# Two-layer hybrid decoder step: prompt tiles merged during the attention, a new tile order around the LayerNorms, and another grouping of the experts

### What is the reference?

```python
for layer in range(2):
    qa, ka, va, qb, kb, vb = project(x, w_in[layer])          # 1024 -> 6 x 512
    oa = dilated_mixture(...)          # softmax attention, 8 heads of 64
    ob = stick_breaking(...)           # 8 heads of 64; samples read paged caches
    mix = concat(rms_norm(oa, g_a), rms_norm(ob, g_b)) @ w_o[layer]
    x = layer_norm(alpha * x + mix)
    if layer == 0:
        f = swiglu(x, w_gate, w_up, w_down)                   # 2816 wide
    else:
        gates = top-2-of-8 softmax of x @ w_router
        f = sum over e of gates[e] * swiglu(x, we_gate[e], we_up[e], we_down[e])  # 3584 wide
    x = layer_norm(alpha * x + f)
```

### What was edited?

- The RMSNorm of prompt tiles 0 and 1 runs at unit 11 of phase 3 and their transposes stand at the end of phase 3, ahead of the last `select`; for that the last eight prompt heads are laid closer together, ending at unit 9. Only the sample tile is left for after the list, and the `w_o` products of tile 0 stand around its transpose.
- `w_o` goes tile 0, tile 2, tile 1, and so do the LayerNorms ("mix" and "ffn") and the last `w_down` chunks.
- In layer 0 the gate and up products of the first two feature tiles are made in two pieces: the columns of token tile 0, then, once all is there, the other 160 columns. In layer 1 the first projections are the K and V chunks of tile 0, then of tile 1; the chunks of `w_in` are loaded in a matching order, to other slots.
- The accumulator of the experts begins with `ALPHA * x` in place of zeros, so the last LayerNorm needs no product and sum of its own, and works on the accumulator.
- `SETS` goes from (0, 7), (1, 6, 3), (2, 5, 4), in blocks (2,1), (3,1,1), (2,1,1), to (0, 7, 6), (1, 5, 4), (2, 3), in blocks (2,1,1), (3,1,1), (2,1). The third expert's blocks are gathered one step later.

```diff
@@ -49,7 +49,7 @@
 CAP = (2, 3, 2, 1, 1, 1, 1, 1)
-SETS = ((0, 7), (1, 6, 3), (2, 5, 4))
+SETS = ((0, 7, 6), (1, 5, 4), (2, 3))
 BLOCK_LIST = [(pos, k) for some in SETS for pos in some for k in range(CAP[pos])]
@@ -143,10 +143,10 @@
-PROJ_SLOTS = ((2, 3, 4, 5, 6, 0), (0, 6, 1, 2, 3, 4))
+PROJ_SLOTS = ((2, 3, 4, 5, 6, 0), (1, 0, 6, 3, 2, 4))
 WO_SLOTS = ((6, 1), (3, 5))
 CYCLE = ((2, 3, 4, 5, 0, 6, 1), (0, 6, 1, 2, 4, 3, 5))
-UNIT_SLOTS = ((1, 2, 3, 4, 5), (5, 0, 6, 1, 2))
+UNIT_SLOTS = ((1, 2, 3, 4, 5), (5, 1, 0, 6, 2))
 WORK_SLOTS = ((5, 6, 0), (2, 3, 4))
@@ -156,8 +156,10 @@
 KV_CHUNKS = (1, 2, 4, 5)
-PROJ_STEPS = [(c, n) for c in range(5) for n in range(T - 1 if c in KV_CHUNKS else FPC)]
+PROJ_ORDER = (1, 2, 0, 4, 3, 5)
+PROJ_STEPS = [(1, 0), (2, 0), (1, 1), (2, 1)] + [(c, n) for c in (0, 4, 3) for n in range(T - 1 if c in KV_CHUNKS else FPC)]
 PROJ_STEPS += [("sample", None)] + [(5, n) for n in range(T - 1)]
+TILE_ORDER = (0, 2, 1)
 PROJ_UNITS = len(PROJ_STEPS)
@@ -182,9 +184,10 @@
 HEAD_PLACES = {"score": [(0, 1), (0, 3), (0, 6), (0, 9), (0, 12), (1, 8), (1, 11), (2, 7)] +
-               [(2, 10), (2, 12), (3, 1), (3, 3), (3, 5), (3, 7), (3, 9), (3, 11)],
+               [(2, 9), (2, 11), (3, 0), (3, 1), (3, 3), (3, 4), (3, 6), (3, 7)],
                "probs": [(0, 4), (0, 7), (0, 10), (1, 0), (1, 3), (1, 11), (2, 1), (2, 10)] +
-               [(2, 12), (3, 1), (3, 3), (3, 5), (3, 7), (3, 9), (3, 11), (3, 12)]}
+               [(2, 12), (3, 0), (3, 2), (3, 3), (3, 5), (3, 6), (3, 8), (3, 9)]}
+RMS_PLACE = (3, 11)
@@ -206,13 +209,18 @@
                 steps.append(("weigh", phase - 1))
+            if (phase, n) == RMS_PLACE:
+                steps += [("rms", t) for t in range(T - 1)]
         if phase < 2:
                 steps += [("turn", 1, 0), ("turn", 1, 1)]
+            if phase == 3:
+                steps += [("merge", t) for t in range(T - 1)]
             steps.append(("select", g))
-    return steps + [("sum", turned)]
+    assert turned is None
+    return steps
...
@@ -302,7 +310,7 @@
         first = MOE_STEPS.index((some, some[0], 0))
-        places = [(first + 5, b) for pos in some[2:] for b in blocks_of(pos)]
+        places = [(first + 6, b) for pos in some[2:] for b in blocks_of(pos)]
         if i:
...
@@ -683,7 +691,7 @@
                 if L == 1:
-                    for c in range(6):
+                    for c in PROJ_ORDER:
                         load(names[L, "proj", c])
...
@@ -1046,21 +1065,29 @@
                         value_unit(step[1], step[2])
+                    elif step[0] == "merge":
+                        src_tok = o_or_acc
+                        pe.wait_ge(rms_scaled, T * L + step[1] + 1)
+                        rows_to_feature(units + UNIT_AT[step], step[1])
                     elif step[0] == "select":
                         select(step[1])
+
+                w_o = [None, None]
+
+                def w_o_rows(t, c):
+                    w_o[c] = w = arrived(pe, (L, "wo", c))
+                    b = bank(2 + 2 * t + c)
+                    for k in range(KD):
+                        last = pe.matmul(b, qT[:, k, t * P:t * P + P], w[:, k, :], start=k == 0, stop=k == KD - 1)
+                    last.then_inc(wo_done, 1)
+
+                pe.wait_ge(tp_free, units + UNIT_AT["merge", 0] + 2)
+                w_o_rows(0, 0)
+                pe.wait_ge(rms_scaled, T * L + T)
+                rows_to_feature(tp_at[L, "merge"], T - 1)
+                w_o_rows(0, 1)
+                pe.wait_ge(tp_free, tp_at[L, "mix"])
                 pe.wait_ge(d_ocopied, OUTS * (L + 1))
-
-                src_tok = o_or_acc
-                token_to_feature(tp_at[L, "merge"], [lambda t: pe.wait_ge(rms_scaled, T * L + t + 1)] * T)
-
-                pe.wait_ge(tp_free, tp_at[L, "mix"])
-                w_o = [arrived(pe, (L, "wo", c)) for c in range(2)]
-                for t in range(T - 1):
-                    for c, w in enumerate(w_o):
-                        b = bank(2 + 2 * t + c)
-                        for k in range(KD):
-                            last = pe.matmul(b, qT[:, k, t * P:t * P + P], w[:, k, :], start=k == 0, stop=k == KD - 1)
-                        last.then_inc(wo_done, 1)
                 for k in range(KD // 2):
@@ -1068,23 +1095,38 @@
                 last.then_inc(wo_done, 1)
+                for c in range(2):
+                    w_o_rows(1, c)
                 src_tok = x_tok
-                token_to_feature(tp_at[L, "mix"], [lambda t: pe.wait_ge(ln_done, 2 * T * L + t + 1)] * T)
-                pe.wait_ge(tp_free, tp_at[L, "mix"] + 6)
-                pe.wait_ge(wo_added, 6 * (L + 1))
+                for i in range(2):
+                    normed_tile(L, "mix", 2 * T * L, i)
+                if L == 1:
+                    normed_tile(L, "mix", 2 * T * L, 2)
+                    pe.wait_ge(tp_free, tp_at[L, "mix"] + 6)
+                    pe.wait_ge(wo_added, 6 * (L + 1))
                 if L == 0:
+                    def gate_and_up(f, weights, cols):
+                        for a, w in enumerate(weights):
+                            j = f % FPC
+                            for k in range(KD):
+                                last = pe.matmul(bank(2 + 2 * (f % 2) + a)[:, cols], w[:, k, j * P:(j + 1) * P],
+                                                 xTv[:, k, cols], start=k == 0, stop=k == KD - 1)
+                            if cols.stop == TOK:
+                                last.then_inc(gu_done, 1)
+
+                    pe.wait_ge(tp_free, tp_at[L, "mix"] + 2)
+                    for f in range(2):
+                        pe.wait_ge(wo_added, 2 if f == 0 else 6)
+                        gate_and_up(f, [arrived(pe, (L, x, 0)) for x in "gu"], slice(0, P))
+                    normed_tile(L, "mix", 2 * T * L, 2)
+                    pe.wait_ge(tp_free, tp_at[L, "mix"] + 6)
                     for c, m in DENSE_CHUNKS:
-                        wg, wu = arrived(pe, (L, "g", c)), arrived(pe, (L, "u", c))
-                        for j in range(m):
-                            f = FPC * c + j
+                        weights = [arrived(pe, (L, x, c)) for x in "gu"]
+                        for f in range(FPC * c, FPC * c + m):
                             if f >= 2:
                                 pe.wait_ge(gu_free, f - 1)
-                            for a, w in enumerate((wg, wu)):
-                                for k in range(KD):
-                                    last = pe.matmul(bank(2 + 2 * (f % 2) + a)[:, 0:TOK], w[:, k, j * P:(j + 1) * P],
-                                                     xTv[:, k, :], start=k == 0, stop=k == KD - 1)
-                                last.then_inc(gu_done, 1)
+                            gate_and_up(f, weights, slice(P if f < 2 else 0, TOK))
                     pe.wait_ge(gu_free, DENSE_F)
@@ -1111,12 +1153,11 @@
                     rest = [(c, m, arrived(pe, (L, "d", c))) for c, m in DENSE_CHUNKS[DOWN_WHOLE:]]
-                    for t in range(T):
+                    for t in TILE_ORDER:
                         for c, m, w in rest:
                         last.then_inc(down_done, 1)
-                    token_to_feature(tp_at[L, "ffn"], [lambda t: pe.wait_ge(ln_done, T + t + 1)] * T)
...
@@ -1328,10 +1372,28 @@
+                def rms(t):
+
+                    r = ROWS[t]
+                    if t == 0:
+                        act.wait_ge(o_copied, n0 + 2 * HEADS)
+                    if t == 2:
+                        act.wait_ge(d_ocopied, OUTS * (L + 1))
+                    for m in range(2):
+                        st.did(act.activation(mean_sq_out[0:r, :], o_or_acc[0:r, t, m * WID:(m + 1) * WID], ACT.Square,
+                                              accum_out=norm[0:r, t, m:m + 1]))
+
+                    act.wait_ge(sq_done, T * L + t + 1)
+                    act.activation(norm[0:r, t, 4:6], norm[0:r, t, 2:4], ACT.Sqrt).then_inc(rms_root, 1)
+
                 for step in ORDER:
                         head_exponentials(step[1])
+                    elif step[0] == "rms":
+                        rms(step[1])
+                    elif step[0] == "merge":
+                        tile_to_feature(u, step[1], qT, lambda k: g_mix[:, L, k:k + 1])
                     elif step[0] == "probs":
...
@@ -1478,7 +1529,7 @@
                 st.go(v.scalar_tensor_tensor(x, x, n[:, 20:21], ln_gb[0:r, 0, :], ALU.subtract, ALU.mult))
-                v.wait_ge(ln_root, base + t + 1)
+                v.wait_ge(ln_root, base + i + 1)
                 st.did(v.reciprocal(n[:, 19:20], n[:, 23:24]))
...
@@ -1645,31 +1714,18 @@
-                for t in range(T):
-                    r = ROWS[t]
-                    n = norm[0:r, t, :]
-                    v.wait_ge(act_step, 2 * T * L + 2 * (t + 1))
-                    v.tensor_scalar(n[:, 2:4], n[:, 0:2], 1.0 / WID, RMS_EPS, ALU.mult, ALU.add).then_inc(sq_done, 1)
-                    v.wait_ge(rms_root, T * L + t + 1)
```

(97 more changed lines are left out.)

23 lines of the change are left out of this document (7 added, 16 removed).

### What does the profiler show before the change?

How to read it: one execution, slowest core, us unless ns; L and a number is a source line. 1 busy time by engine, 2 the same in 40 slices (tenths; PEclk the granted TensorE clock), 3 DMA queues, 4 the chain that set the end, 5 groups by cost and what they waited for, 6 DMA issues and landing times.

```text
span 2083.7 us, 23595 instructions
## 1 busy us (share of the span) xinstructions
PE 1894.3 (91%) x9394; PEld 887.7 (43%) x9394; DVE 679.5 (33%) x1058; ACT 299.4 (14%) x661; POOL 45.0 (2%) x88
## 2 busy tenths in 40 slices
PE   8998778999998998778899999999999999899993
PEld 5555334777435565234333343333333433333341
DVE  0155643434112155644412224123131243213125
ACT  0056231000000066240000100000000000001000
POOL 0020000000000020000000000000000000000000
PEclk9999778999999999788799999999999999999997
DMA  7497976899989297975289987498868997999992
GB/s 286 148 303 249 305 226 249 302 371 351 384 312 292 87 300 250 309 231 212 92 309 346 384 333 280 179 393 307 303 249 307 395 393 287 395 389 391 349 393 85
DMA packets 240561, 610.81 MB, mean 293 GB/s; under 512 B 13506, under 2 KB 16578, under 8 KB 237378
## 3 DMA queue, kind: packets, MB, share of 16 engines
q1 hardware_dynamic: 236482, 537.70, 71.8%
q0 software_dynamic: 3968, 71.57, 9.1%
HBM read 603.33 MB, written 72.74 MB: 324 GB/s over the span
## 4 chain that ended last, share of the span: by engine, by line
PE 81%; DVE 8%; DMA 4%; ACT 3%; issue 2%; SPq 1%; DVEq 0%; ACTq 0%
PE psum L1171 25%; PE psum L1182 13%; PE psum L1085 8%; PE psum L894 5%; PE psum L859 5%; PE psum L1102 4%; PE psum L896 3%; PE psum L1062 3%; PE psum L961 2%; DMA ring<-in_we_gate 2%; PE psum L1017 2%; PE psum L1189 2%; PE psum L1149 2%; PE psum L1162 1%; SPq L759 1%
## 5 line engine op out<-in xcount | busy, mean ns | idle before, releaser
L1171 PE MATMUL psum<-ring,kv_or_h 128*64 128x512 f32 (+1 forms) x3072 | 594.4, 544 | 12.2 <-DMA ring<-in_we_gate 6.1
L1171 PEld LDWEIGHTS psum<-ring,kv_or_h 128*64 128x64 f32 x3072 | 228.3, 138 | 367.4 <-issue 341.0
L1182 PE MATMUL psum<-ring,kv_or_h 128*64 128x512 f32 x1344 | 298.3, 598 | 16.7 <-ACT kv_or_h L1429 11.3
L1790 DVE TENSOR_SCALAR q_or_o<-q_or_o 128x512 f32<-128x512 f32 (+1 forms) x48 | 18.9, 394 | 572.6 <-ACT q_or_o L1422 572.6
L1182 PEld LDWEIGHTS psum<-ring,kv_or_h 128*64 128x64 f32 x1344 | 95.0, 137 | 195.7 <-issue 177.2
L1085 PE MATMUL psum<-xT,ring 128*128 128x288 f32 x704 | 173.2, 410 | 0.4 <-ACT xT L1277 0.4
L859 PE MATMUL psum<-ident,ring 128*128 128x128 f32 (+1 forms) x952 | 132.4, 285 | 22.9 <-ACT ring L1266 15.8
L1085 PEld LDWEIGHTS psum<-xT,ring 128*128 128x128 f32 x704 | 135.1, 192 | 38.2 <-ACT xT L1277 0.5
L1791 DVE RECIPROCAL q_or_o<-q_or_o 128x512 f32<-128x512 f32 (+1 forms) x48 | 141.8, 2953 | 1.6
L1266 ACT COPY ring<-psum 128x512 f32<-128x512 f32 (+1 forms) x240 | 122.4, 580 | 106.2 <-PE psum L859 105.9
L859 PEld LDWEIGHTS psum<-ident,ring 128*128 128x128 f32 (+1 forms) x952 | 104.4, 143 | 77.7 <-issue 36.6
(11 more groups left out here) (220 smaller groups left out, 1244.0 us busy)
## 6 DMA issues: line engine op xcount, KB each, us to landing
ring<-in_we_gate SPq DMA_DIRECT2D x56, 2048.0 KB, 14.4
ring<-in_we_up SPq DMA_DIRECT2D x56, 2048.0 KB, 16.8
ring<-in_we_down SPq DMA_DIRECT2D x56, 2048.0 KB, 17.7
ring<-in_cache_sb_k SPq DMA_DIRECT2D x128, 256.0 KB, 4.5
ring<-in_cache_sb_v SPq DMA_DIRECT2D x128, 256.0 KB, 4.2
out<-in_cache_swa_k POOLq DMA_DIRECT2D x16, 2040.0 KB, 11.1
out<-in_cache_swa_v POOLq DMA_DIRECT2D x16, 2040.0 KB, 11.8
ring<-in_w_in SPq DMA_DIRECT2D x12, 2048.0 KB, 20.6
```

What stands on the lines that cost most here:

```text
L1171: last = pe.matmul(b[BT * h:BT * h + BT, 0:width], x[:, k % FPC, k // FPC, :], moving, start=k == 0, stop=k == KD - 1)
L1182: last = pe.matmul(b[BT * h:BT * h + BT, :], hT_of[:, j, half, :], f[:, h * CH:(h + 1) * CH], start=first and half == 0 and j == 0, stop=f ...
```

### What were the times without the change?

| | before |
|---|---|
| time, median of 3 runs (lowest to highest) | 2086.6 us (2079.86 to 2087.76) |
| the profiled execution, time / span | 2085.5 / 2083.7 us |
| TensorE matmul busy | 1894.3 us (91%) |
| VectorE busy | 679.5 us (33%) |
| ScalarE busy | 299.4 us (14%) |
| chain that ended last | PE 81%, DVE 8%, DMA 4%, ACT 3%, issue 2% |
| HBM | 324 GB/s over the span |
| mean granted TensorE clock | 0.95 |

### What did the forecast say?

The prediction took TensorE, at 91% of the span, to bound the kernel. Its terms, 17 + 6 + 9 + 3 + 3.5 + 6 = 44.5 us, gave 2042 us, between 2024 and 2064 us in 8 of 10 cases.

### What happened to the run time?

Faster: a run takes 1.2% less time than it did.

The changed kernel takes 2058.3 us (median of 4 runs, 2054.61 to 2061.23) beside 2083.66 us for the kernel before in the same session: ratio 0.9881, 95% interval 0.9854 to 0.9908. On a second occasion it took 2057.77 us beside 2084.2 us, ratio 0.9879 (0.9860 to 0.9897). That is 25 to 26 us faster; the prediction said 44.5 us.

What follows compares the result with a forecast made beforehand.

Steps and rivals of the forecast that it cites:

- Merging the prompt tiles during the attention: Between the attention's last product and `w_o`: prompt RMSNorm and transposes moved into phase 3, 8.5 us a layer, 17 in both.
- busy anyway: Prompt transposes, about 4 us of TensorE, move into phase 3, where TensorE was said to be occupied already.
- this hiding place: After the attention, the sample's RMSNorm was to hide behind one `w_o` unit of 3.7 us or more.
- The gaps around the LayerNorms: After `w_o` (14 us) and `w_down` (15 us): gains of 6 us layer 1, 9 us FFN, 3 us layer 0.
- the 6 us foreseen after `w_o` in layer 1: With the sample tile second, its sums and LayerNorm leave the path, bringing 6 us in layer 1 alone.
- Two units: In the FFN gap after `w_down`, two projection units, near 7 us, fill the rest, for 9 us gained.
- the layer 0 gap after `w_o`: 32 early products fill a stretch similar to the FFN gap's, but splitting costs most of it again: 3 us gained.
- The last LayerNorm: At the kernel's end, three sums of 1.22 us disappear, for 3.5 us gained.
- The experts: Ending with a (2,1) set removes most of the 11.3 us waits for gate and down weights: 6 us gained.
- The strongest way to a slower time: First expert set starves some 25 us, dense phase 3 heads take back 17, clock falls earlier: about 2100 us; slower had 0.02.

### Why the direction was right and the size too large

The change makes the kernel 25 us faster (2083.66 to 2058.3 us, ratio 0.9881, interval 0.9854 to 0.9908). The prediction gave 2042 us, with 2058 us inside its range. Its reason was right: TensorE, at 91% of the span, stops for token tiles that VectorE and ScalarE finish, and the change shortens those stops. **The main cause** of the measured gain is that the small sample tile no longer comes last. With the products, sums and LayerNorm of that tile put back behind both prompt tiles (order 0, 1, 2) the kernel took 2072.98 us, 13 us more than the same kernel in the order 0, 2, 1 (2059.91 us; both leave out the early products): half of the whole gain. The two were timed on different occasions, and their ratios to the kernel before, 0.9948 and 0.9880, give 14 us. Of the 13 us, 9.7 lie in the profiles in the three gaps that the order acts on. The second part is around the merge: each stretch from the last value product of the attention to the end of `w_o` shrank by 10 us. By the profiles some 4 us of that in each layer come from the sample tile again, whose RMSNorm and transposes now stand beside the first `w_o` products; no run isolates this. The rest of the 10 us was for the most part paid before, in the attention.

Of the 44.5 us foreseen the two profiles show 28.5: 15.0 of 17 around the merges (20.1 us gained behind the attention, 5.1 lost in it), 10.3 of 18 in the three gaps, 3.8 of 3.5 at the last LayerNorm, and a loss of 0.5 where the experts were to bring 6. That the merges come near their term is in part luck with the clock in layer 0, as said next.

Step by step:

**Merging the prompt tiles during the attention, foreseen at 17 us in both layers: the gap shrank as foreseen, and the denser heads took part of it back.** The stretch behind the value products went from 51.5 to 41.6 us and from 50.9 to 40.8. But the attention before it, where the prompt heads had been pushed together to finish in time, went from 187.6 to 192.2 us in layer 1. In layer 0 it stayed as it was (191.1 and 191.6), but the granted clock of its second half was 0.76 before and 0.84 after: with the merge put back and the heads at their old places, at the same 0.84, it took 185.3 us, and TensorE was busy for 74.3 us of that half, beside 80.4 in the kernel before. At equal clocks the heads cost some 6 us there too, and the merges bring about 9 us, not 15: an estimate from these stretches. And with the merge put back behind the attention and the heads at their old places the kernel took 2061.82 us, only 4 us more than the changed kernel. The step that failed is that the prompt's work costs nothing in phase 3, as TensorE is "busy anyway" there: closer heads make TensorE wait for VectorE (3.4 us in 36 us at the score products, none with the old places), and the attention grew by 4 to 6 us a layer. What remains of the gain with the merge of the prompt tiles put back is the sample tile's: about 4 us off each of these stretches (51.5 and 50.9 to 47.6 and 46.4 us). One `w_o` unit, read as 3.7 us, is 7.4 (29.78 us for four units of sixteen records), which made this hiding place only larger.

**The gaps around the LayerNorms, foreseen at 6 + 9 + 3 us: 2.8, 3.8 and 3.7.** Two steps of this were mis-sized. First, the gaps were read from the end of the last prompt product to the next stage, 14 and 15 us, though the sample tile's own products stand in them and only move. The timeline of the kernel before around `w_down`, with that product (L1097) and the transposes (L859):

```profile
620.27 2.78 PE L1097 MATMUL psum<-ring,kv_or_h 128*32 128x512 f32 x24
622.98 1.09 PE L859 MATMUL psum<-ident,x_tok 128*128 128x128 f32 x8
631.57 3.25 PE L859 MATMUL psum<-ident,x_tok 128*128 128x128 f32 x16 [7.50 <-ACT xT L1277]
635.18 1.33 PE L896 MATMUL psum<-xT,ring 128*128 128x288 f32 x2 [0.36 <-ACT xT L1277]
```

The gap was 12.1 us, not 15, and after `w_o` 10.7, not 14 (3.6 us of sample products). So of the 6 us foreseen after `w_o` in layer 1, 3.6 were only moved: the gap went from 10.7 to 7.9 us. Second, a unit of eight products was counted as eight records; the trace has sixteen, 7.13 us, for a unit. Two units are then 14 us, which should fill the whole gap after `w_down`, and yet little was gained. The timeline after shows why, ScalarE (ACT) beside TensorE:

```profile
609.68 1.04 PE L867 MATMUL psum<-ident,x_tok 128*128 128x128 f32 x8
...
613.11 0.20 ACT L1433 ACTIVATE norm<-norm 128x1 f32<-128x1 f32 x1 [5.86 <-DVE norm L1529]
613.22 1.06 ACT L1321 COPY xT<-psum 128x512 f32<-128x512 f32 x2
...
614.32 10.10 PE L913 MATMUL psum<-ring,xT 128*128 128x512 f32 x16 [3.60 <-ACT xT L1321]
624.36 0.68 PE L867 MATMUL psum<-ident,x_tok 32*128 32x32 f32 x8
...
624.97 7.13 PE L913 MATMUL psum<-ring,xT 128*128 128x512 f32 x16
...
631.94 1.04 PE L867 MATMUL psum<-ident,x_tok 128*128 128x128 f32 x8
...
633.70 2.84 PE L913 MATMUL psum<-ring,xT 128*128 128x512 f32 x6 [0.73 <-ACT xT L1321]
```

Tile 0 was normed long before, but its transposes stand behind the last `w_down` product in TensorE's program, and their copies (L1321) behind the square root of the *last* tile (L1433) in ScalarE's, which makes all three roots before the first copy. The transposes were done at 610.7 us and the copies began at 613.2, so the roots held them for 2.5 us. The "early" products began 4.5 us after the last `w_down` product, and 2.1 us of transposes and waits for the other tiles stand between and behind the two units: 6.6 us without products beside 8.5 in the kernel without early products. And the first unit took 10.10 us in place of 7.13. Granted clock in two stretches after (the sixth number behind the length):

```profile
615.00:620.00 5.00, 5.00 (x7) 2.02 (x6) 0.66 (x1) 0.00 (x0) 0.00 (x0) 0.50 0.89 290
625.00:630.00 5.00, 5.00 (x13) 2.35 (x13) 0.15 (x1) 0.34 (x2) 0.00 (x0) 1.00 0.96 313
```

After the idle 3.6 us the clock was at its lower level (0.50, that is 1.2 GHz) and only then at 1.00 (2.4 GHz). The Trainium skill, "TensorE: Matmul & The Clock Gate", section "What's actually happening", says that a monitor sets the clock by how busy the array has been of late; the trace agrees, with 0.50 behind the wait and 1.00 after the first unit. With the old groups of experts, the same wait of 3.60 us was followed by a first unit of 7.13 us at a clock of 1.00, so this cost does not come every time. In the layer 0 gap after `w_o` the step that missed is another: the split of the products was to cost most of what they fill, and it cost 0.9 us (173.22 us of gate and up products before, 9.94 and 164.18 us after). Without the early products the kernel took 2059.91 us, so they bring about 2 us at most: the order, not the fill, is what gained here.

**The last LayerNorm, foreseen at 3.5 us: 3.8.** Three sums of 1.22 us are gone (19.2 to 15.5 us from its first operation to the end).

**The experts, foreseen at 6 us: nothing, because of a cost behind the last product.** The waits for weights went from 15.4 to 8.7 us, 6.7 us where 6 were foreseen, and the expert stretch from 1045.5 to 1035.1. Another 3.3 us of these 10.4 are the products of three scatter groups (1.1 us each), which only moved behind the last product. But what was won there was lost behind that product. The results of a finished block are scattered one token tile at a time after each later product group. With the last set in blocks (2,1,1), six such groups follow the end of the two-block expert; with (2,1), only three. So seven scatter groups, not four, ran behind the last product, each at 2.8 to 3.7 us, as each group's products wait for the sums of the one before, and the stretch to the last LayerNorm grew from 15.6 to 26.5 us. With the old groups of experts put back the kernel took 2058.37 us beside 2057.77 us, the same, and its last stretch 17.4 us beside 26.5. That no products are left to hide this work was in plain view in the schedule and was not counted.

**The strongest way to a slower time**, an unfilled ring, dense heads and a low clock, held in kind for the heads alone, and came to 4 to 6 us a layer, less than the merges gained. The clock of the second half of the attention did not fall (0.76 before and 0.84 after in layer 0, 0.82 and 0.82 in layer 1), and the waits for weights fell.

What stays open: the profiles of identical code differ by some us through the granted clock, so single terms under about 3 us, the net of the grouping among them, are not settled by these runs. That the roots hold the first copies for 2.5 us is read from the trace; what the early products would bring without it is not shown, as no kernel with copies made between the roots was run.

### What carries over to other kernels?

When tiles pass one after another through a norm, put the small one in the middle: its chain then hides behind the last large tile's products, which was worth 13 us in time here, 9.7 of them seen in three gaps, with no work removed. Before counting on "early" products, read every engine's program order for that tile, not only TensorE's: here the first tile's copies stood behind a ScalarE root of the last tile, and 14 us of products brought about 2 us. And when a schedule is regrouped, count what is left to run beside the last results: here 6.7 us fewer waits for weights were lost in a tail that grew by 10.9 us.

### What did the runs show of the hardware that was not expected?

The same code in the same place was granted different clocks: the first projection unit of layer 1 took 10.10 us in the changed kernel and 7.13 us in the kernel that differs only in the later expert groups, with the same wait of 3.60 us ahead of it:

```profile
608.96 7.13 PE L913 MATMUL psum<-ring,xT 128*128 128x512 f32 x16 [3.60 <-ACT xT L1321]
```

By its first expert product that profile was 8.4 us earlier than a profile of the changed kernel from the same occasion, with nothing different in the code up to there; 2 us of it were there at the end of the layer 0 projections. The clock had effect in the attention too: its layer 0 took 191.1 us at 0.76 in its second half and 185.3 us at 0.84, with the prompt heads at the same places. Differences of a few us between two profiles are therefore no evidence for a change without a stretch that shows the mechanism.
